# Expert output rows kept in DRAM and fetched per token, instead of a scatter by TensorE after every expert

**Trace summary.** The page is one execution under the profiler, slowest core; times in us unless marked ns, Lnnn a source line. Parts: engine busy times, 40 slices in busy tenths (PEclk is TensorE's granted clock), DMA queues, the critical chain, the costliest instruction groups (busy, mean ns, idle before and its releaser), DMA issues. The chain is left out here.

```text
span 1499.0 us, 19386 instructions
## 1 busy us (share of the span) xinstructions
PE 1464.6 (98%) x6781; PEld 1211.0 (81%) x6781; DVE 1207.4 (81%) x983; ACT 1010.6 (67%) x917; POOL 13.3 (1%) x25
## 2 busy tenths in 40 slices
PE   8989999999988999999999999999999999999997
PEld 6868888877877788888888888888888888888885
DVE  6886554556887888988898898898898889889885
ACT  6656344366656677777777777777777776777775
POOL 3000000000000000000000000000000000000000
PEclk9989999999989999999999999999999999999999
DMA  9514555544414799999999999999999989999980
GB/s 352 201 56 172 193 196 180 188 164 170 170 56 169 256 364 373 367 360 380 338 354 375 367 357 379 355 349 364 373 369 357 378 337 356 371 373 356 379 310 29
DMA packets 61757, 434.38 MB, mean 290 GB/s; under 512 B 7250, under 2 KB 7448, under 8 KB 9880
## 3 DMA queue, kind: packets, MB, share of 16 engines
q1 hardware_dynamic: 60328, 431.13, 76.1%
q0 software_dynamic: 1248, 2.69, 0.5%
q10 hardware_dynamic: 144, 0.07, 0.0%
HBM read 432.80 MB, written 1.05 MB: 289 GB/s over the span
## 5 line engine op out<-in xcount | busy, mean ns | idle before, releaser
L312 DVE TENSOR_TENSOR w_lo<-raw,w_hi 128x2048 fp32r<-128x2048 f32 x409 | 929.3, 2280 | 191.6 <-ACT w_hi L306 190.1
L306 ACT ACTIVATE w_hi<-raw 128x2048 fp32r<-128x2048 f32 x409 | 780.4, 1910 | 292.2 <-PE ps L323 291.9
L321 PE MATMUL ps<-w_hi,x_hi 128*128 128x512 f32 (+1 forms) x1184 | 468.8, 396 | 9.6 <-DVE x_lo L1034 3.3
L323 PE MATMUL ps<-w_hi,x_lo 128*128 128x512 f32 (+1 forms) x1184 | 460.7, 389 | 0.0
L322 PE MATMUL ps<-w_lo,x_hi 128*128 128x512 f32 (+1 forms) x1184 | 460.4, 389 | 0.0
L321 PEld LDWEIGHTS ps<-w_hi,x_hi 128*128 128x128 f32 x1184 | 224.2, 189 | 55.5 <-issue 5.2
L323 PEld LDWEIGHTS ps<-w_hi,x_lo 128*128 128x128 f32 x1184 | 224.0, 189 | 46.8
L322 PEld LDWEIGHTS ps<-w_lo,x_hi 128*128 128x128 f32 x1184 | 224.3, 189 | 43.0
L321 PE MATMUL ps<-w_hi,ff_hi 128*128 128x512 f32 x528 | 205.6, 389 | 1.4 <-DVE ff_lo L1200 1.4
L323 PE MATMUL ps<-w_hi,ff_lo 128*128 128x512 f32 x528 | 205.6, 389 | 0.0
L322 PE MATMUL ps<-w_lo,ff_hi 128*128 128x512 f32 x528 | 205.4, 389 | 0.0
(11 more groups left out here) (248 smaller groups left out, 835.8 us busy)
## 6 DMA issues: line engine op xcount, KB each, us to landing
raw<-moe_w_gu_d SPq DMA_DIRECT2D x224, 1024.0 KB, 4.8
raw<-moe_w_down_d SPq DMA_DIRECT2D x112, 1024.0 KB, 5.0
raw<-ffn_w_gu_d SPq DMA_DIRECT2D x22, 1024.0 KB, 4.8
raw<-w_in_d SPq DMA_DIRECT2D x18, 1024.0 KB, 4.8
raw<-ffn_w_down_d SPq DMA_DIRECT2D x11, 1024.0 KB, 4.7
raw<-w_out_d SPq DMA_DIRECT2D x8, 1024.0 KB, 4.8
raw<-ple_w_gate_d SPq DMA_DIRECT2D x8, 1024.0 KB, 5.8
raw<-w_in_d SPq DMA_DIRECT2D x4, 544.0 KB, 8.7
```

Source lines behind the costliest of these rows:

```text
L306: nc.scalar.activation(w_hi[:, c % SPLIT, 0:w], raw[:, c % RING, 0:w], ACT.Copy).then_inc(hi_ready, 1)
L312: nc.vector.tensor_tensor(w_lo[:, c % SPLIT, 0:w], raw[:, c % RING, 0:w], w_hi[:, c % SPLIT, 0:w].bitcast(F32), ALU.subtract).then_inc(lo_ ...
L321: nc.tensor.matmul(acc, xh, wh, start=start, stop=False)
L323: return nc.tensor.matmul(acc, xl, wh, start=False, stop=stop)
```

**Old kernel.**

- median of 3 runs: 1501.11 us (1500.45 to 1502.75)
- profiled execution: 1500.83 us, span 1499.0 us, granted clock 0.989
- PE busy: 1464.6 us (98%), 6781 instructions
- DVE busy: 1207.4 us (81%), 983 instructions
- ACT busy: 1010.6 us (67%), 917 instructions
- POOL busy: 13.3 us (1%), 25 instructions
- DMA: 434.38 MB, mean 290 GB/s

**Task.**

```python
def moe_swiglu(h, router_w, w_gu, w_down):
    ...
    logits = (xf @ router_w).astype(jnp.float32)
    top_val, top_idx = lax.top_k(logits, TOP_K)
    gates = jax.nn.softmax(top_val, axis=-1)
    ...
    def expert_block(args):
        xb, e = args
        return swiglu(xb, w_gu[e], w_down[e])

    ys = lax.map(expert_block, (xs, block_e)).reshape(m_rows, d)
    out = jnp.zeros((t, d), jnp.float32).at[row_tok].add(ys.astype(jnp.float32) * row_w[:, None])
```

**Patch.** The output rows of every expert, but the last, are copied from PSUM by ScalarE and written to a buffer in DRAM, from ScalarE's DMA queue. VectorE computes, once, for each token the two rows of the buffer that hold its outputs and their gates. In the last expert GpSimd fetches these rows, token by token, with four indirect transfers (two outputs x two halves of the tokens), and VectorE adds them to h, after the third, fourth and (two of them) fifth block. The last expert's rows are still scattered by TensorE. The part of the buffer that may be read without having been written is filled with zeros at the start of the program.

```diff
+        row_of = sb("row_of", [2, TT], I32)
+        y_rows = nc.dram_tensor("y_rows", ((1 + 2 * N_EXP) * P, D), F32, kind="Internal").ap()
...
+        place, own_gate = (lam_mul[:, 0, i, 0:TT * N_EXP].rearrange("p (t e) -> p t e", t=TT) for i in range(2))
+        pair_row, pair_gate = (lam_mul[:, 1, 0, i:i + 2 * TT].rearrange("p (c t) -> p c t", c=2) for i in (0, 2 * TT))
+        earlier, bound = lam_mul[:, 1, 1, 0:TT], lam_mul[:, 1, 1, TT:TT + 1]
+        y_parts = [a[:, :, :].rearrange("p j n -> p (j n)") for a in (yc, ysq)]
+        kept = [[xn[:, t, :] for t in range(TT)],
+                [aT[:, :, :].rearrange("p t n -> p (t n)"), state[:, :, :].rearrange("p i n -> p (i n)")]]
...
+            pool.wait_ge(zeros_ready, 1)
+            pool.dma_start(y_rows[N_EXP * P:, :].rearrange("(p b) (a n) -> p (b a) n", p=P, a=2),
+                           zeros[:, :].bitcast(F32).rearrange("p (b n) -> p b n", b=1).broadcast_to([P, 2 * (N_EXP + 1), 512])
+                           ).then_inc(y_zeroed, 16)
...
+            pool.wait_ge(rows_placed, 1)
+            pool.wait_ge(y_complete, 1)
+            for c in range(2):
+                for t in range(TT):
+                    pool.indirect_dma_start(kept[c][t], None, y_rows[:, :], bass.IndirectOffsetOnAxis(ap=row_of[:, c, t:t + 1], axis=0)
+                                            ).then_inc(kept_landed, 16)
...
+            def rows_out(n):
+
+                for half in range(2):
+                    nc.scalar.activation(y_parts[half], ps[:, 4 + half, :], ACT.Copy).then_inc(m_yhi, 1)
+                    act.wait_ge(m_yhi, n * 2 + (half + 1))
+                    act.dma_start(y_rows[bass.ds(n * P, P), 512 * half:512 * half + 512], y_parts[half]).then_inc(y_landed, 16)
...
-                for half in range(2):
-                    expert_out_hi(half)
+                rows_out(n)
...
+                act.wait_ge(y_landed, n * 32 + 32)
...
+                plain_block(g0 + 1)
+                act.wait_ge(y_landed, n * 32 + 32)
+                if pair is None:
+                    act.sem_inc(y_complete, 1)
+                with act.Fori(2, N_MB - 2) as j:
                     plain_block(g0 + j)
-                scatter_rows(n)
+                if pair is None:
+                    last_pickT()
...
-            def add_rows(n, t):
-
-                dve.wait_ge(m_scattered, n * 2 + (t + 1))
-                nc.vector.scalar_tensor_tensor(
-                    out=h[:, t, :], in0=ps[:, 6:8, :].rearrange("p b n -> p (b n)"),
-                    scalar=e_gate[:, t, bass.ds(n, 1)], in1=h[:, t, :], op0=ALU.mult,
+            def places():
+                link(nc.vector.tensor_scalar(place, slot_of[:, :, 0:N_EXP], P - 0.5, float(N_EXP * P - P), ALU.is_ge, ALU.mult))
+                link(nc.vector.tensor_tensor(place, place, slot_of[:, :, 0:N_EXP], ALU.add))
+                link(nc.vector.scalar_tensor_tensor(
+                    out=place, in0=cst[:, K_IOTA:K_IOTA + N_EXP].rearrange("p (o e) -> p o e", o=1).broadcast_to([P, TT, N_EXP]),
+                    scalar=float(P), in1=place, op0=ALU.mult, op1=ALU.add))
+                link(nc.vector.scalar_tensor_tensor(out=place, in0=place, scalar=float(P), in1=chosen[:, :, :], op0=ALU.add,
+                                                    op1=ALU.mult))
+                link(nc.vector.tensor_reduce(pair_row[:, 0, :], place, AX.X, ALU.max))
+                link(nc.vector.tensor_reduce(pair_row[:, 1, :], place, AX.X, ALU.add))
+                link(nc.vector.tensor_tensor(pair_row[:, 1, :], pair_row[:, 1, :], pair_row[:, 0, :], ALU.subtract))
+                for c in range(2):
+                    link(nc.vector.tensor_tensor(own_gate, place, spread(pair_row[:, c, :], N_EXP), ALU.is_equal))
+                    link(nc.vector.tensor_tensor(own_gate, own_gate, eg2, ALU.mult))
+                    link(nc.vector.tensor_reduce(pair_gate[:, c, :], own_gate, AX.X, ALU.add))
+
+                link(nc.vector.tensor_scalar(bound, count_max, P + 0.5, float(N_EXP * P), ALU.is_gt, ALU.mult))
+                link(nc.vector.tensor_scalar(bound, bound, N_EXP * P - 0.5, None, ALU.add))
+                link(nc.vector.tensor_scalar(earlier, pair_row[:, 0, :], bound, None, ALU.is_lt))
+                link(nc.vector.tensor_tensor(pair_gate[:, 0, :], pair_gate[:, 0, :], earlier, ALU.mult))
+                link(nc.vector.tensor_tensor(pair_row[:, 0, :], pair_row[:, 0, :], earlier, ALU.mult))
+                nc.vector.tensor_copy(row_of[:, 1, :], pair_row[:, 1, :])
+                link(nc.vector.tensor_scalar(row_of[:, 0, :], pair_row[:, 0, :], float(P), None, ALU.max))
+                dve.sem_inc(rows_placed, 1)
+
+            def add_kept(c, t):
+
+                if (c, t) == (0, 0):
+                    dve.wait_ge(kept_landed, 16 * 2 * TT)
+                nc.vector.scalar_tensor_tensor(out=h[:, t, :], in0=kept[c][t], scalar=pair_gate[:, c, t:t + 1],
+                                               in1=h[:, t, :], op0=ALU.mult, op1=ALU.add).then_inc(m_added, 1)
...
-                expert_out_lo(n)
-                for c in range(7, 10):
+                for c in range(7, 11):
                     split_lo(dve, T_MOE + c, g)
-                add_rows(n, 0)
-                split_lo(dve, T_MOE + 10, g)
                 mult(g + 2, T_MOE + 7, g)
                 split_lo(dve, T_MOE + 11, g)
-                add_rows(n, 1)
...
             def odd_expert(n, g0, pair=None):

                 first_block(n, g0)
-                with dve.Fori(1, N_MB - 2) as j:
-                    plain_block(g0 + j)
+                if pair is None:
+                    plain_block(g0 + 1)
+                    for i in range(2 * TT):
+                        if i < N_MB - 4:
+                            plain_block(g0 + (2 + i))
+                        add_kept(i // TT, i % TT)
...
+            places()
...
-            def scatter(n, t):
-
-                if t:
-                    pe.wait_ge(m_added, n * 2 + 1)
-                else:
-                    pe.wait_ge(m_pickT_copied, n + 1)
-                    pe.wait_ge(m_ylo, n * 2 + 2)
-                for m in range(2):
-                    cols = slice(512 * m, 512 * m + 512)
-                    nc.tensor.matmul(ps[:, 6 + m, :], pickT[:, t * P:(t + 1) * P], y_hi[:, cols],
-                                     start=True, stop=False)
-                    ins = nc.tensor.matmul(ps[:, 6 + m, :], pickT[:, t * P:(t + 1) * P], y_lo[:, cols],
-                                           start=False, stop=True)
-                ins.then_inc(m_scattered, 1)
...
-            def first_blocks(n, g0, odd):
+            def first_blocks(n, g0, odd, last=False):
 
                 gate_up(T_MOE + 4, g0, g0 + 1, odd)
-                scatter(n, 0)
+                pe.wait_ge(m_yhi, n * 2 + 2)
                 down(T_MOE + 8, g0, g0, start=True)
-                scatter(n, 1)
-                for t in range(TT):
-                    ins = transpose(ps[:, 3, t * P:(t + 1) * P], pick[:, t, odd * P:(odd + 1) * P].bitcast(F32))
-                ins.then_inc(m_pickT, 1)
+                if last:
+                    for t in range(TT):
+                        ins = transpose(ps[:, 3, t * P:(t + 1) * P], pick[:, t, P:2 * P].bitcast(F32))
+                    ins.then_inc(m_pickT, 1)
...
```

More of the change, by code:

```diff
@@ L281, in build @@
         m_half = sem("m_half")
+        y_landed, rows_placed, kept_landed = sem("y_landed"), sem("rows_placed"), sem("kept_landed")
+        y_complete, y_zeroed = sem("y_complete"), sem("y_zeroed")
         rows_hi_ready, rows_lo_ready = sem("rows_hi_ready"), sem("rows_lo_ready")
@@ L803, in plain_block, with last_pickT @@
                     split_hi(act, T_MOE + c, g)
-            def scatter_rows(n):
-                act.wait_ge(m_pickT, n + 1)
+            def last_pickT():
+                act.wait_ge(m_pickT, 1)
                 nc.scalar.activation(pickT[:, :], ps[:, 3, 0:SEQ], ACT.Copy).then_inc(m_pickT_copied, 1)
@@ L819, in odd_expert @@
                 first_block(n, g0)
-                with act.Fori(1, N_MB - 2) as j:
+                plain_block(g0 + 1)
[3 more added lines that the diff above has]
+                with act.Fori(2, N_MB - 2) as j:
                     plain_block(g0 + j)
-                scatter_rows(n)
+                if pair is None:
+                    last_pickT()
                 g = g0 + (N_MB - 2)
@@ L843, in odd_expert @@
                     split_hi(act, T_MOE + c, g)
+            act.wait_ge(y_zeroed, 16)
             expert_rows_hi(0, 0)
@@ L866, in _ @@
                 norm_hi(5, 1, V_PLE, half)
-            act.wait_ge(m_added, again * (2 * N_EXP) + 2 * N_EXP + 2)
+            act.wait_ge(m_added, 2 * TT + 2)
             norm_stats(5)
@@ L1285, in expert_rows_lo, with last_out_lo @@
                                         x_hi[:, 4 * half:4 * half + 4, :].bitcast(F32), ALU.subtract).then_inc(m_xlo, 1)
-            def expert_out_lo(n):
```

(46 more changed lines are left out.)

**Outcome.** New time over old: 0.996, so close to no change.

The changed kernel takes 1493.99 us (median of 12 runs, 1492.24 to 1497.96) against 1501.18 us before (12 runs, 1497.09 to 1502.85). The ratio of the two kernels is 0.996, 95% interval 0.9952 to 0.9968: faster by 0.4%, or 0.48% by the medians. The forecast was a gain of 0.84%.

The account below looks back on a forecast made before the run. The prediction took TensorE to bound the expert stage: 1501.1 us, less 15.6 us for removed scatters and transposes, plus 3.0 us of added costs, gives 1488.5 us, range 1484.5 to 1496 us.

Parts of the forecast that it names:

- the sum of the added costs: Over the whole changed kernel, the new writes, fill, small operations and fetch add 3.0 us to the time.
- TensorE sets the pace: In the expert stage TensorE is the bound, its 512-column products following each other every 0.225 us.
- The scatter's worth: On TensorE, 64 scatter products removed save 14.4 us and 14 pick-matrix transposes 1.2 us, together 15.6 us.
- The row writes on ScalarE: Each expert writes 0.5 MB on ScalarE's queue, 1.4 us of transfer per expert, which should be covered.
- the ring of tiles: In the weight loads, six tiles should cover each expert's 1.4 us of write transfer; no load waits were visible.
- The chain of 20 small VectorE operations: After the first block, about 20 chained operations cost perhaps 4 us on VectorE, of which 0.5 us counts.
- Mostly hidden by VectorE's lead: After the first block, VectorE's lead hides most of the small operations' perhaps 4 us, leaving 0.5 us.
- The fetch in the last expert: Four indirect transfers bring 2 MB, 5.5 us of transfer within a 16.8 us block; delayed weight loads cost 1.5 us.
- The zero fill: Issued at about 23 us, 4.7 MB take about 12 us of the DMA engines, 1 us of it on TensorE.
- The other side: Weight loads can't run faster; 10.7 MB extra add 29 us, half exposed: about 1505 us. Slower by over 0.2%: chance 0.06.

**Why the direction was right and the size was wrong.**

The forecast was 1488.5 us, with a range of 1484.5 to 1496 us; the kernel took 1493.99 us against 1501.18, which is inside the range. But of the 12.6 us forecast it gained only 7.2 by the medians (57%), and 6.0 by the ratio of 0.996 (48%). What failed is the sum of the added costs: 3.0 us were put down for them, and they are 9.3 us. Most of that is one cost that the forecast left out, the time that waiting for the row copies and issuing their writes takes from ScalarE.

The words used below: the weights come in tiles, of which ScalarE splits off the high part and VectorE the remainder just ahead of TensorE. A block is a seventh of an expert's work, six tiles. The first block of each expert is the one that held the scatter; a plain block has nothing else in it. "The stage" is all experts together.

**The main cause, outright.** Taking the scatters out gave 16.3 us of TensorE's time. More than half was lost again, 9.3 us, because the new work stands on the engines that feed TensorE: the largest part, 5.5 us, is ScalarE's. It waits for the end of each row copy and issues its write, between two weight tiles. With these waits and issues moved to GpSimd, with the same bytes, the kernel took 1488.8 us (ratio to the kernel before 0.9914, interval 0.99 to 0.9927, against 0.996 with them on ScalarE), and the first block of the experts 2 to 7 fell from 17.5 to 16.79 us, exactly a plain block.

Point by point:

- **TensorE sets the pace: right.** Its 512-column products follow every 0.227 us before and after, and plain blocks take 16.79 us in both.
- **The scatter's worth, forecast 15.6 us: right, slightly low.** First blocks took 18.85 us and a plain one 16.79: 8 x 2.06 = 16.5 us, less 0.2 us for the two transposes that the last expert keeps, is 16.3 us. The reading of the start-to-start time, not of the 0.39 us that each product is shown to last, was what made this term right. The whole stage from the first transposes of the activations on went from 948.4 to 943.1 us; with the writes issued by GpSimd, the small operations moved ahead of the stage and the last expert's adds set apart, it takes 932.8, which is 15.6 us less than before.
- **The row writes on ScalarE: the step that failed.** The forecast weighed them as 1.4 us of transfer per expert, covered by the ring of tiles, and that was right: with every row written twice the blocks were still 16.79 us long, and the time was 1490.3 us, within the error of that with single writes (1488.8 us). Left out, and so put at nothing, was what a write costs the engine that issues it. Behind each of its two copies ScalarE stands for 0.56 and 0.68 us, in which it waits for the copy's end and spends 0.34 us on the issue, and the copies no longer overlap. That puts 1.49 us more between two weight tiles. TensorE lost 0.74 us in each of the experts 2 to 7 and 1.1 us in the last: 5.5 us. In the first expert it lost nothing: with the chain out of the way its first block took 16.85 us with ScalarE's issues and 16.86 with GpSimd's. ScalarE was busy only 68% of the time, and that share says nothing about a place where a tile's split starts 4.3 us ahead of TensorE's first product with it (868.49 and 872.79 us).
- **The chain of 20 small VectorE operations that works out rows and gates, forecast 0.5 us: too low, the second step that failed.** It runs from 503.27 us, and the next remainder starts at 507.57 us: 4.3 us between two tiles, and TensorE stood 2.56 us for that remainder. Its first block was 21.34 us long, 4.55 over a plain one; 1.6 us of it are products at half rate, which in the kernel before fall ahead of this block. That leaves 3.0 us. With the chain replaced by two fills, and GpSimd issuing the writes, the block took 16.87 us in place of 19.80. With the chain moved to where VectorE had stood 3.5 us, the time stayed at 1493.74 us: the gap went, but the first products came 1.5 us later. "Mostly hidden by VectorE's lead" was wrong: of 4.3 us only 1.3 were hidden.
- **The fetch in the last expert, forecast 1.5 us for delayed weight loads: too high, and wrong in cause.** No one waited for a weight load. But that the rows fitted in was luck. The forecast gave them one block, 16.8 us, for 5.5 us of transfer; from GpSimd's first start to the last landing it took 20.4 us, and VectorE came for them after 20.2, so it waited 0.3 us. In the five other kernels with the fetch it waited 0.4 to 0.6 us, and the block with that wait took 16.82 to 17.17 us in place of 16.79. The last two adds follow each other without a tile between them, 2.4 us of work, and TensorE stood 0.4 us for the next remainder; the block at the end is 14.82 us long in place of 14.06. That is 0.8 us.
- **The zero fill, forecast 1 us: nothing seen.** The stages before the experts took the same time to 0.2 us, with the fill in flight. (In three of the other traces they took 2.1 to 3.8 us longer, with the same fill and a lower granted clock from 48 to 96 us, 0.86 to 0.89 in place of 0.93.) The fill and the fetch were put 1.7 us too high together, which hid a part of the miss.
- **The balance.** 16.3 - 5.5 - 3.0 - 0.8 = 7.0 us; the traces differ by 1499.0 - 1491.8 = 7.2 us.
- **The other side**, loads that can't run faster, so that half of 10.7 MB more traffic shows and the kernel takes about 1505 us: it did not happen. (By its own terms it comes to 1501.1 - 15.6 + 3.0 + 14.6 = 1503 us; the traffic grew by 11.0 MB.) The stage moved 368 GB/s in place of 358, the stretch with the fetch (1375 to 1440 us) 405. A tile landed after 6.9 us in place of 4.8, and no engine waited for one. Why it lands later is open: the loads from 885 to 930 us, where no row write is in flight, landed after 7.0 us, and doubling the writes left it at 6.9.

The Trainium skill, in "DMA: Bandwidth & Descriptors", section "Issuing engines are not separate DMA queues", says that transfers from different engines interleave on the same DMA engines and that issuing from several "will only save the time on the sequencer it takes to initiate the DMA, which is usually small relative to the DMA itself". The runs agree with both halves: the row writes landed after 5.4 and 7.9 us (medians of the two halves) when ScalarE issued them and after 5.8 and 7.0 when GpSimd did, and the issue on ScalarE is 0.34 us beside them. But it was the small part that counted: with the wait ahead of it, it cost 5.5 us in the sum, because it sat in ScalarE's order between two tiles.

**What to carry to other kernels.**

Where two engines prepare each tile just ahead of a third, price new work on them by the gap that it opens between two tiles, not by their busy share: here 1.5 us on ScalarE cost 0.74 us of a first block in six experts, 1.1 us in one and nothing in one, and 4.3 us on VectorE cost 3. Let an idle engine wait for a result and issue its write, and look at where a block's length stands against the shortest one of its kind; that difference shows at once what is left to gain.

**What the runs showed of the hardware that wasn't expected.**

- Small operations cost by the piece. VectorE's operations on 128x2 elements took about 0.16 us, those on 128x16 elements 0.17 us, and most started 0.21 us after the one they depend on, so that 20 of them with the way back to a tile took 4.3 us. The Trainium skill, in "VectorE: DVE Perf Modes", section "The TRN2 errata — SBUF-src ops pay a fixed extra latency per instruction", has operations from SBUF pay a fixed cost each, so that many small ones pay it many times; these rows agree. VectorE in the changed kernel:

```profile
504.10 0.17 DVE L1337 TENSOR_REDUCE lam_mul<-lam_mul 128x2 f32<-128x16 f32 x1
504.31 0.17 DVE L1338 TENSOR_REDUCE lam_mul<-lam_mul 128x2 f32<-128x16 f32 x1
504.51 0.16 DVE L1339 TENSOR_TENSOR lam_mul<-lam_mul 128x2 f32<-128x2 f32 x1
504.70 0.17 DVE L1341 TENSOR_TENSOR lam_mul<-lam_mul 128x16 f32<-128x16 f32 x1
```

- TensorE's half rate (the lower of its two levels, 1.2 GHz in place of 2.4) wanders. Eight products at about 0.43 us each in place of 0.227, 1.6 us lost in all, come at 491 us in the kernel before, 1.5 us after a stand of 3.12 us; in the changed kernel a stand of 3.01 us at the same place has none, and they follow the stand of 2.56 us, at 511 us; with GpSimd's issues the same two stands are followed by none. Why, stays open. One such stretch, 1.6 us, is almost a quarter of what this change gave, so a single trace's total must be read block by block.
- The DMA engines had more to give than their busy share of 95% in the kernel before suggested. From 1375 to 1440 us they moved 405 GB/s in the changed kernel against 363 before, at a share of 0.99 against 0.96. With 4.2 MB more writes on top of GpSimd's issues the plain blocks and the first blocks stayed at the same length to 0.01 us, though loads landed 44% later than in the kernel before (6.9 against 4.8 us).
